# Gate and up projections of a feed-forward half-step: seven block products with nested sums, gathered in PSUM, and a first feature pair by plain products on transposed x

## The chip, the cores and the metric

The kernel runs on 8 cores of one Trainium2 chip, one launch. Every core computes the first feed-forward half-step for all 1,024 tokens, and the later stages for its own 128. The cores do not wait for each other. The metric is the device time of the slowest core in microseconds.

## The reference, cut to what matters

The first line of the layer is the stage that is changed; the rest (mixers, second half-step, final norm) stays as it is.

```
def rmsnorm(x, g):
    y = x * lax.rsqrt(jnp.mean(x * x, axis=-1, keepdims=True) + EPS)
    return y * g
def swiglu(x, w_gate, w_up, w_down):
    return (jax.nn.silu(x @ w_gate) * (x @ w_up)) @ w_down
x = x + 0.5 * swiglu(rmsnorm(x, norm_ffn1[l]), w1_gate[l], w1_up[l], w1_down[l])
```

x is 1024 x 1024 float32 and w_gate and w_up are 1024 x 2816.

## The kernel before

Every float32 operand is split in two: ScalarE writes a high part (`a_w_hi`, `b_hi`), VectorE the low part, which is the operand minus its high part (`a_w_lo`, `b_lo`). A product is then three matmuls on TensorE (`split_product`, lines 89 to 91): high x high, high x low, low x high, each 128 x 128 weights by 512 columns.

`first_half` computes gate and up. The 2,816 features are 11 pairs of 256 (two blocks of 128), so there are 22 matrices s = 2a + m: pair a, m = 0 gate, m = 1 up. A matrix (256 features x 1024 inputs) times x (1024 inputs x 1024 tokens) is cut into 2 x 2 blocks and done by seven block products instead of eight (`PRODUCTS`, Strassen's form). A block product is 4 steps along the inputs of 3 matmuls, 12 matmuls into one PSUM bank; 22 x 7 products make 1,848 matmuls. GpSimd forms the five sums of weight blocks of a matrix (`weight_sum`, `a_w_sum`), whose place the low parts then take. The sums of x blocks (`b_sum`) are formed once. ScalarE copies a product to the blocks that it is the first to reach (`take`, into `gate_acc` and `up_acc`), VectorE adds it to the others, eight adds per matrix, and the products go round eight banks. Then ScalarE does silu on the gate pair, VectorE multiplies it into `up_acc` (L550), GpSimd forms five sums of the result (`sum_act`), and SyncE stores the result and the sums in DRAM for the down projection.

At the start x comes in by rows. ScalarE squares it for the norm, VectorE and ScalarE scale the rows, TensorE transposes them (L595), and ScalarE and VectorE take the transposed tiles from PSUM with the gain.

The order is written out by hand, engine by engine (`sync`, `gpsimd`, `scalar`, `vector`, `tensor`), with semaphores. `SEQUENCE` is the order of the products: pair 0 interleaves gate and up, later matrices run one after the other. In the steady part step (s, n) of ScalarE and VectorE makes the weights of product n of matrix s + 1 and reads product n of matrix s. SyncE loads the raw weights of matrix s + 2 when all weight sums of s are formed and VectorE has written all low parts of s. `second_half` follows without a barrier and starts with the down projection.

Of the kernel before, what the change touches and what calls it, by code (L numbers as in the profile page):

```python
# [25 lines left out]
P = 128  # L26
# [129 lines left out]
PLAN = destinations()
A_SUMS = [n for n, (a, _, _) in enumerate(PRODUCTS) if a[1] is not None]
# [5 lines left out]
SEQUENCE = [(s, n) for n in range(NPROD) for s in range(2)] + [(s, n) for s in range(2, MATS) for n in range(NPROD)]  # L163
PLACE = {sn: i for i, sn in enumerate(SEQUENCE)}


def counted():


    copied, added, whole = {}, {}, {}  # L170
    for s, n in SEQUENCE:
        for block, _, first in PLAN[n]:
            table = copied if first else added
            table[s, n, block] = len(table) + 1
        whole[s] = len(added)
    return copied, added, whole


COPIED, ADDED, WHOLE = counted()
EARLY = 4  # L180

FIRST_NEXT = {4: (0, 1, 2, 3), 5: (4, 5), 6: (6,)}
# [7 lines left out]

ACT_SUMS = (0, 2, 5, 6, 4)
# [3 lines left out]
DIRECT = {n: b[0] for n, (_, b, _) in enumerate(PRODUCTS) if b[1] is None}  # L195


def first_half(nc, mem, x_dram, norm_gain, w_gate, w_up, act_dram, ident, banks, down):

    sem = lambda s: mem.semaphore(f"a_{s}")  # L200
    QK = KD // 2

    place = {0: 7, 1: 23, 5: 39, 2: 55, 3: 71, 4: 87, 6: 103}
    high_at = lambda n: place[n] + 8 * (n == 5)
    low_at = lambda n: place[n] + 8 * (n != 5)
    b_hi = [mem.at(f"b_hi{n}", high_at(n), [P, QK, BANK], F32R) for n in range(NPROD)]
    b_lo = [mem.at(f"b_lo{n}", low_at(n), [P, QK, BANK], F32R) for n in range(NPROD)]  # L210
    b_sum = [mem.at(f"b_sum{n}", low_at(n), [P, QK, BANK]) for n in range(NPROD)]
    h_block = {A11: mem.at("h11", 103, [P, QK, BANK]), A21: mem.at("h21", 111, [P, QK, BANK]),
               A12: mem.at("h12", 39, [P, QK, BANK]), A22: mem.at("h22", 47, [P, QK, BANK])}
    x = mem.at("a_x", 71, [P, TT, D])
    squares = mem.at("a_squares", 39, [P, TT, D])
    acc = [mem.at("gate_acc", 119, [P, 2, 2, BANK]), mem.at("up_acc", 127, [P, 2, 2, BANK])]
    act_sums = mem.at("act_sums", 207, [P, len(ACT_SUMS), BANK])

# [10 lines left out]
    identity_zeroed, identity_made = sem("identity_zeroed"), sem("identity_made")  # L229
    x_loaded = [sem(f"x_loaded{t}") for t in range(TT)]  # L230
    gain_loaded, squared, mean_ready, root_ready = (sem(s) for s in "gain_loaded squared mean_ready root_ready".split())
    rstd_ready, turned = sem("rstd_ready"), sem("turned")
    scaled_by_scalar, scaled_by_vector = sem("scaled_by_scalar"), sem("scaled_by_vector")
    float_by_scalar, float_by_vector = sem("float_by_scalar"), sem("float_by_vector")
    summed_by_pool, summed_by_vector = sem("b_summed_by_pool"), sem("b_summed_by_vector")
    b_high, b_ready = sem("b_high"), sem("b_ready")
    raw_loaded = [sem("gate_loaded"), sem("up_loaded")]
    w_summed = sem("w_summed")
# [6 lines left out]
    act_view = act_dram.rearrange("(a p) (n t) -> a p n t", p=P, n=NPROD)  # L245

# [11 lines left out]
    def sums_through(s, n):  # L258

        rank = A_SUMS.index(n) + 1  # L260
        return 2 * (rank - 1) + s + 1 if s < 2 else s * len(A_SUMS) + rank

    def high_weights(act, s, n):
        a, m = divmod(s, 2)
        left, right, _ = PRODUCTS[n][0]
        if right is None:
            act.wait_ge(raw_loaded[m], 16 * (a + 1))
            source = raw_block(m, left)
        else:
# [12 lines left out]

    def add_blocks(eng, n, done, ks=slice(0, QK)):
        left, right, sign = PRODUCTS[n][1]
        eng.tensor_tensor(b_sum[n][:, ks], h_block[left][:, ks], h_block[right][:, ks], ALU.add if sign > 0 else ALU.subtract)\
           .then_inc(done, 1)

    def float_operand(n):
        left, right, _ = PRODUCTS[n][1]
        return h_block[left] if right is None else b_sum[n]  # L290

    def turned_order(half):

        return list(range(KD)) if half == 0 else list(range(QK, KD)) + list(range(QK))

    def direct_tiles(n):

        part, half = DIRECT[n]
        for k in range(QK):
            kd = part * QK + k  # L300
            yield k, half * KD + turned_order(half).index(kd) + 1, banks[turn_bank(half, kd)], gain[:, kd:kd + 1]

    PIECES = (slice(0, QK // 2), slice(QK // 2, QK))

    def sync(sp):
        def load_x(tiles):
            for t in tiles:
                sp.dma_start(x[:, t, :], x_dram[t * P:(t + 1) * P, :]).then_inc(x_loaded[t], 16)

        load_x(range(4))  # L310
        with nc.allow_non_contiguous_dma(reason="a gain per partition"):
            sp.dma_start(gain[:], norm_gain.rearrange("o (k p) -> p (o k)", p=P)).then_inc(gain_loaded, 16)
        load_weights(sp, 0)
        load_weights(sp, 1)
        load_x(range(4, TT))
        for a in range(PAIRS_F):
            for m in range(2):
                s = 2 * a + m
                if a + 1 < PAIRS_F:

                    sp.wait_ge(w_summed, len(A_SUMS) * (max(s, 1) + 1))
                    sp.wait_ge(w_ready[m], NPROD * (a + 1))
                    load_weights(sp, s + 2)
                if m == 0 and a:
                    store_act(sp, a - 1)

    def gpsimd(pool):

        pool.memset(ident[:], 0.0).then_inc(identity_zeroed, 1)
        pool.wait_ge(identity_zeroed, 1)  # L330
        pool.affine_select(out=ident[:], in_=ident[:], compare_op=ALU.not_equal, fill=1.0, base=0,
                           pattern=[[-1, P]], channel_multiplier=1).then_inc(identity_made, 1)

        def weight_sum(s, n):
            m = s % 2
            left, right, sign = PRODUCTS[n][0]
            if s >= 2:
                pool.wait_ge(product_done, PLACE[s - 2, n] + 1)
            pool.tensor_tensor(w_sum[m][:, n], raw_block(m, left), raw_block(m, right),  # L339
                               ALU.add if sign > 0 else ALU.subtract).then_inc(w_summed, 1)  # L340

        def weight_sums(s):
            pool.wait_ge(raw_loaded[s % 2], 16 * (s // 2 + 1))
            for n in A_SUMS:
                weight_sum(s, n)
                if s % 2 == 0 and s >= 4 and n == A_SUMS[0]:
                    sum_act(s // 2 - 2)
# [10 lines left out]

        for n in A_SUMS:
            for m in range(2):  # L360
                pool.wait_ge(raw_loaded[m], 16)
                weight_sum(m, n)
        pool.wait_ge(float_by_scalar, KD)
        pool.wait_ge(float_by_vector, KD)
        pool.wait_ge(turned, HALVES * KD)
        for ks in PIECES:
            add_blocks(pool, 4, summed_by_pool, ks)
        pool.wait_ge(summed_by_vector, 4)
        for ks in PIECES:
            add_blocks(pool, 5, summed_by_pool, ks)  # L370
        add_blocks(pool, 6, summed_by_pool, PIECES[0])
        for s in range(2, MATS):
            weight_sums(s)
        for a in range(PAIRS_F - 2, PAIRS_F):
            sum_act(a)

    def scalar(act):
        def square(tiles):
            for t in tiles:
                act.wait_ge(x_loaded[t], 16)  # L380
                act.activation(squares[:, t], x[:, t], ACT.Square, accum_out=sumsq[:, t:t + 1]).then_inc(squared, 1)

        def statistics(half):
# [27 lines left out]
        def high_both(n):  # L411
            for s in range(2):
                high_weights(act, s, n)
# [1918 lines left out]
```

## Time and profile before

| what | us |
|---|---|
| timed, median of 2 (1063.93 to 1073.48) | 1068.71 |
| the profiled execution, its own time | 1061.26 |
| its span, slowest core (core 4) | 1059.5 |
| spans of the eight cores | 1045.3 to 1059.5 |
| TensorE busy in the span | 988.6 (93%) |
| VectorE, ScalarE, GpSimd busy | 711.1, 452.4, 419.4 |
| end of the first feed-forward's gate and up products on TensorE | 472.2 |

PE is TensorE's matmuls, PEld its weight loads, DVE VectorE, ACT ScalarE, POOL GpSimd, SP SyncE; L12 is a line of the kernel. Overlapping matmuls each have their own duration, so busy time says where TensorE is idle, and the distance between starts says what a matmul costs.

### The profile page before, as it was taken

What the parts mean: (1) busy time and instruction counts of PE and PEld (TensorE: products, weight loads), DVE (VectorE), ACT (ScalarE), POOL (GpSimd) and SP (SyncE); (2) the same over time, 40 slices, a digit from 0 to 9 for tenths busy, and PEclk for the clock granted to TensorE, in tenths of its full rate; (3) what the DMA queues carried; (4) which work ended last, traced back from release to release, by engine and by line L of the source; (5) the groups of instructions that cost most, each with busy time, mean ns of one, the idle gap of its engine ahead of it and who ended that gap; (6) DMA issues with size and microseconds to landing.
All of it is one profiled execution on the core that took longest, in us unless ns stands there. A gap on an engine that the chain in (4) does not pass through costs nothing. (4 is left out here: it accounts for less than half of the span.)

```text
span 1059.5 us, 12074 instructions; the slowest of 8 cores (1045.3 to 1059.5 us)
## 1 busy us (share of the span) xinstructions
PE 988.6 (93%) x4479; PEld 803.5 (76%) x4479; DVE 711.1 (67%) x872; ACT 452.4 (43%) x683; POOL 419.4 (40%) x218
## 2 busy tenths in 40 slices
PE   3768999999999999998899999999999997899996
PEld 2657888888888888887788888788778887657775
DVE  4887988668667767745777657852688626649753
ACT  6552543342432423332433433632346432467654
POOL 3475876367456556404455214300000005014554
PEclk9899999999999999999899999999999999899999
DMA  7004243323224124179963335002224306997990
GB/s 238 1 1 119 109 150 110 100 90 118 91 90 149 60 94 145 70 239 309 322 181 110 94 104 175 1 1 100 85 80 129 52 1 110 292 311 258 308 318 22
DMA packets 100780, 141.29 MB, mean 133 GB/s; under 512 B 20497, under 2 KB 68818, under 8 KB 99314
## 3 DMA queue, kind: packets, MB, share of 16 engines
q1 hardware_dynamic: 91506, 123.05, 37.3%
q10 hardware_dynamic: 9024, 17.30, 5.3%
q8 instruction: 36, 0.59, 0.2%
q0 software_dynamic: 192, 0.16, 0.1%
q14 instruction: 22, 0.18, 0.0%
HBM read 119.69 MB, written 20.81 MB: 133 GB/s over the span
## 5 line engine op out<-in xcount | busy, mean ns | idle before, releaser
L89 PE MATMUL bank<-b_hi,a_w_hi 128*128 128x512 f32 x616 | 242.6, 394 | 21.8 <-DVE b_lo L521 12.7
L90 PE MATMUL bank<-b_lo,a_w_hi 128*128 128x512 f32 x616 | 241.5, 392 | 0.0
L91 PE MATMUL bank<-b_hi,a_w_lo 128*128 128x512 f32 x616 | 241.4, 392 | 0.0
L89 PEld LDWEIGHTS bank<-b_hi,a_w_hi 128*128 128x128 f32 x616 | 116.7, 189 | 50.5 <-issue 13.0
L91 PEld LDWEIGHTS bank<-b_hi,a_w_lo 128*128 128x128 f32 x616 | 116.7, 189 | 24.5
L90 PEld LDWEIGHTS bank<-b_lo,a_w_hi 128*128 128x128 f32 x616 | 116.7, 189 | 23.8
L89 PE MATMUL bank<-down_hi,act_hi 128*128 128x512 f32 x308 | 122.2, 397 | 8.5 <-DVE down_lo L798 8.1
L90 PE MATMUL bank<-down_lo,act_hi 128*128 128x512 f32 x308 | 121.7, 395 | 0.0
L91 PE MATMUL bank<-down_hi,act_lo 128*128 128x512 f32 x308 | 121.5, 395 | 0.0
L281 DVE TENSOR_TENSOR a_w_lo<-a_w_sum,a_w_hi 128x512 fp32r<-128x512 f32 x110 | 115.9, 1058 | 7.3 <-ACT a_w_hi L274 7.3
L339 POOL TENSOR_TENSOR a_w_sum<-raw_up 128x512 f32<-128x512 f32 x55 | 78.5, 1433 | 105.1 <-PE bank L91 69.1
L774 POOL TENSOR_TENSOR down_sum<-down,down 128x1024 f32<-128x1024 f32 (+1 forms) x30 | 72.4, 2416 | 115.6 <-DVE down_lo L798 104.0
L339 POOL TENSOR_TENSOR a_w_sum<-raw_gate 128x512 f32<-128x512 f32 x55 | 85.8, 1578 | 61.6 <-DMA raw_gate<-w_gate 55.9
L540 DVE TENSOR_TENSOR up_acc<-up_acc,bank 128x512 f32<-128x512 f32 x88 | 58.4, 684 | 57.0 <-PE bank L91 30.0
L2068 POOL TENSOR_TENSOR f_d_lo<-f_down,f_d_hi 128x2048 fp32r<-128x2048 f32 x11 | 58.4, 5306 | 88.9 <-ACT f_d_hi L2080 88.9
L2011 DVE TENSOR_TENSOR f_w_lo<-f_raw,f_w_hi 128x2048 fp32r<-128x2048 f32 x22 | 64.3, 2924 | 25.5 <-ACT f_w_hi L2005 25.5
L426 ACT ACTIVATE up_acc<-bank 128x512 f32<-128x512 f32 x44 | 25.1, 598 | 127.4 <-PE bank L91 109.2
L89 PEld LDWEIGHTS bank<-down_hi,act_hi 128*128 128x128 f32 x308 | 58.9, 191 | 23.2 <-DVE act_lo L794 5.6
L794 DVE TENSOR_TENSOR act_lo<-raw_act,act_hi 128x1024 fp32r<-128x1024 f32 (+1 forms) x42 | 64.9, 1545 | 16.9 <-ACT act_hi L782 16.9
L274 ACT ACTIVATE a_w_hi<-a_w_sum 128x512 fp32r<-128x512 f32 x110 | 62.6, 623 | 14.9 <-POOL a_w_sum L339 14.9
L91 PEld LDWEIGHTS bank<-down_hi,act_lo 128*128 128x128 f32 x308 | 59.0, 191 | 12.5
L90 PEld LDWEIGHTS bank<-down_lo,act_hi 128*128 128x128 f32 x308 | 58.9, 191 | 12.0
(280 smaller groups left out, 1778.5 us busy)
## 6 DMA issues: line engine op xcount, KB each, us to landing
raw_act<-act_scratch ACTq DMA_DIRECT2D x30, 512.0 KB, 4.3
act_scratch<-act_sums SPq DMA_DIRECT2D x11, 1280.0 KB, 4.8
proj_raw<-w_in SPq DMA_DIRECT2D x48, 256.0 KB, 4.9
raw_gate<-w_gate SPq DMA_DIRECT2D x11, 1024.0 KB, 5.4
raw_up<-w_up SPq DMA_DIRECT2D x11, 1024.0 KB, 5.6
f_raw<-w_gate SPq DMA_DIRECT2D x11, 1024.0 KB, 13.3
f_raw<-w_up SPq DMA_DIRECT2D x11, 1024.0 KB, 16.2
f_down<-w_down SPq DMA_DIRECT2D x11, 1024.0 KB, 12.4
```

The source lines that it names most:

```text
L89: pe.matmul(out, w_hi, r_hi, start=first, stop=False)
L90: pe.matmul(out, w_hi, r_lo, start=False, stop=False)
L91: return pe.matmul(out, w_lo, r_hi, start=False, stop=last)
L274: act.activation(w_hi[m][:, n], source, ACT.Copy).then_inc(w_high[m], 1)
L281: dve.tensor_tensor(w_lo[m][:, n], source, w_hi[m][:, n].bitcast(F32), ALU.subtract).then_inc(w_ready[m], 1)
L339: pool.tensor_tensor(w_sum[m][:, n], raw_block(m, left), raw_block(m, right), ALU.add if sign > 0 else ALU.subtract).then_inc(w_summed, 1)
L426: act.activation(acc[m][:, block[0], block[1]], banks[PLACE[s, n] % 8][:], ACT.Copy, scale=float(sign))\
L540: dve.tensor_tensor(part, part, banks[PLACE[s, n] % 8][:], ALU.add if sign > 0 else ALU.subtract)\
L774: pool.tensor_tensor(self.b_sum[rank % self.RING_SUM][:, 0:width], first, second, ALU.add if sign > 0 else ALU.subtract).then_inc(self.sum ...
L794: dve.tensor_tensor(self.a_lo[i][:, 0:width], self.raw_act[k % self.RAW_A][:, 0:width], self.a_hi[i][:, 0:width].bitcast(F32), ALU.subtrac ...
L2011: dve.tensor_tensor(lo, raw, hi.bitcast(F32), ALU.subtract).then_inc(self.w_ready, 1)
L2068: pool.tensor_tensor(d_lo[c % 2][:], weights.down[c % RING][:], d_hi[c % 2][:].bitcast(F32), ALU.subtract)\
```

## The change

The sums are nested now. S1 = A21 + A22, S2 = S1 - A11, S3 = A11 - A21, S4 = A12 - S2 for the weights (four instead of five), T1 to T4 in the same way for x. The products that belong together are added by TensorE in PSUM: 0 and 2 in one bank (group X), 1, 3 and 5 in another (Y), 4 and 6 in a third (Z). Between two of a group the bank is read: ScalarE copies 0 and 0 + 2, VectorE adds the others, five adds per matrix (six in pair 1). The first matmul of a later member of a group waits for that read. Pair 0 is no longer done by block products but by plain ones: two token halves, eight steps along the inputs, four banks, 192 matmuls. x comes in transposed already (`x_t`, made on the way in), so the 64 transposes go. The first half is multiplied with the gain only; its squares are added up and summed over partitions by TensorE, the inverse root is spread to all partitions by a matmul with a diagonal, and VectorE scales the outputs of pair 0 with it afterwards. The second half is normed before use. The x blocks for the block products are normed in the meantime. Pair 1 runs its products in the order 0, 2, 6, 4, 1, 3, 5, gate and up in turn, and all later pairs in the order 0 to 6. ScalarE's queue takes the loads of the first gate weights and the gain. The code from `second_half` on is the same.

```
+S1, S2, S3, S4 = 4, 1, 3, 6
+T1, T2, T3, T4 = 4, 1, 3, 5
+FIRST_ORDER = (0, 2, 6, 4, 1, 3, 5)
+SEQUENCE = [(s, n) for n in FIRST_ORDER for s in (2, 3)] + [(s, n) for s in range(4, MATS) for n in ORDER]
+GROUP = {0: "X", 2: "X", 1: "Y", 3: "Y", 5: "Y", 4: "Z", 6: "Z"}
+group_of = lambda s, n: (s, "V" if s < 4 and n == 6 else GROUP[n])
+def added_product(pe, out, w_hi, w_lo, r_hi, r_lo, first, last):
+    pe.matmul(out, w_hi, r_hi, start=first, stop=False, skip_group_check=True)
+    pe.matmul(out, w_hi, r_lo, start=False, stop=False, skip_group_check=True)
+    return pe.matmul(out, w_lo, r_hi, start=False, stop=last, skip_group_check=True)
...
     def low_weights(dve, s, n):
+        if n == S1:
+            dve.wait_ge(w_summed, SUMMED[s, S2])
+        if n == S2 and s >= 4:
+            dve.wait_ge(w_summed, SUMMED[s, S4])
+        dve.wait_ge(w_high[m], weight_rank(s, n))
...
     def sync(sp):
+        for m in range(2):
+            sp.wait_ge(w_ready[m], 4)
+            load_weights(sp, 2 + m)
+        store_act(sp, 0)
+        for a in range(1, PAIRS_F):
             for m in range(2):
                 if a + 1 < PAIRS_F:
+                    s = 2 * a + m
+                    sp.wait_ge(w_summed, max(SUMMED[s, n] for n in (S1, S2, S3, S4)))
+                    sp.wait_ge(w_ready[m], 4 + NPROD * a)
                     load_weights(sp, s + 2)
...
     def gpsimd(pool):
+        for s in (2, 3):
+            early_s4(s)
+        sum_act(0)
+        for n in (S1, S2, S3):
+            for s in (2, 3):
+                weight_sum(s, n)
+        for s in range(4, MATS):
+            pool.wait_ge(raw_loaded[s % 2], 16 * (s // 2 + 1))
+            for n in (S1, S2, S3, S4):
+                weight_sum(s, n)
+            if s % 2:
+                sum_act(s // 2 - 1)
...
     def vector(dve):
+        for i in range(2):
+            low_sum(T4, i)
+            low_weights(dve, 2 + i, 5)
+        for n in (0, 1):
+            low_weights(dve, 4, n)
+        for s in (2, 3):
+            read(s, 3)
+        for n in (2, 3, 4):
+            low_weights(dve, 4, n)
+        for s in (2, 3):
+            read(s, 5)
+        multiply(1)
...
     def tensor(pe):
+        for kd in range(KD):
+            plain(0, kd)
+            if kd == 5:
+                pe.wait_ge(square_added, KD - 1)
+                for t in range(4):
+                    last = pe.matmul(banks[2][:, t:t + 1], square_sum[:, t * P:(t + 1) * P], ones[:, 0:1], start=True, stop=True)
+            if kd == 6:
+                spread(1, 3)
+        for kd in range(KD):
+            plain(1, kd)
+            if kd == 1:
+                spread(0, 4)
         for s, n in SEQUENCE:
+            previous = before_in_group[s, n]
+            if previous is not None:
+                wait_bank_read(pe, s, previous)
```

Two places in the order of instructions. First VectorE, at the end of the first pair of block products. In the kernel before these are the last low weights of pair 0 (gate, then up), the low parts of the x sum, the adds of the products before, and then the low weights of pair 1:

```order
L281 TENSOR_TENSOR a_w_lo0_113<-a_w_sum0_115,a_w_hi0_111 128x512
L281 TENSOR_TENSOR a_w_lo1_114<-a_w_sum1_116,a_w_hi1_112 128x512
L521 TENSOR_TENSOR b_lo6_92<-b_sum6_99,b_hi6_85 128x1024 x2
L540 TENSOR_TENSOR gate_acc_106<-gate_acc_106,bank0 128x512 x2
L540 TENSOR_TENSOR up_acc_107<-up_acc_107,bank1 128x512 x2
L281 TENSOR_TENSOR a_w_lo0_113<-a_w_sum0_115,a_w_hi0_111 128x512
L281 TENSOR_TENSOR a_w_lo0_113<-raw_gate_109,a_w_hi0_111 128x512
```

All adds of earlier products stand ahead of the first low weight of the next pair. In the changed kernel the same place is the end of pair 1 (a_w_lo0 is gate, a_w_lo1 up; the fourth and fifth rows are products 0 and 1 of pair 2, the sixth and seventh the reads of product 3 of pair 1):

```order
L673 TENSOR_TENSOR b_lo5_91<-b_sum5_96,b_hi5_84 128x1024
L368 TENSOR_TENSOR a_w_lo0_124<-raw_gate_120,a_w_hi0_122 128x512
L673 TENSOR_TENSOR b_lo5_91<-b_sum5_96,b_hi5_84 128x1024
L368 TENSOR_TENSOR a_w_lo1_125<-raw_up_121,a_w_hi1_123 128x512
L368 TENSOR_TENSOR a_w_lo0_124<-raw_gate_120,a_w_hi0_122 128x512
L368 TENSOR_TENSOR a_w_lo0_124<-a_w_sum0_126,a_w_hi0_122 128x512
L686 TENSOR_TENSOR gate_acc_105<-gate_acc_105,bank2 128x512
L686 TENSOR_TENSOR up_acc_106<-up_acc_106,bank3 128x512
L368 TENSOR_TENSOR a_w_lo0_124<-raw_gate_120,a_w_hi0_122 128x512
```

Two low weights of the next pair now stand ahead of the reads of product 3, whose banks product 5 uses again. Second SyncE, the loads up to the third pair; before, with what each waits for:

```order
L249 DMA raw_gate_109<-w1_gate 128x8x256
L249 DMA raw_up_110<-w1_up 128x8x256
L308 DMA a_x_104<-x 128x1024 x4
L249 DMA raw_gate_109<-w1_gate 128x8x256 [waits a_gate_ready,a_w_summed]
L249 DMA raw_up_110<-w1_up 128x8x256 [waits a_up_ready,a_w_summed]
```

and in the changed kernel:

```order
L397 DMA f22_99<-x_t 128x4x512
L320 DMA raw_gate_120<-w1_gate 128x8x256 [waits a_gate_ready]
L320 DMA raw_up_121<-w1_up 128x8x256 [waits a_up_ready]
L325 DMA act_scratch<-up_acc_106 128x1024 [waits a_act_ready]
L327 DMA act_scratch<-act_sums_107 128x2560 [waits a_act_summed]
L320 DMA raw_gate_120<-w1_gate 128x8x256 [waits a_gate_ready,a_w_summed]
L320 DMA raw_up_121<-w1_up 128x8x256 [waits a_up_ready,a_w_summed]
```

The loads of pair 1 wait for the plain weights' low parts alone now; those of pair 2 wait for the last low weights of pair 1 (the second and fourth rows of the changed VectorE piece).

## Rows read from the trace of the kernel before

**Rows 1.** Busy time by stage: stage, PE, PEld, DVE, ACT, POOL, clock, DMA.

```profile
100.00:150.00 50.00, 50.00 (x222) 41.40 (x222) 46.75 (x51) 21.55 (x36) 41.91 (x23) 1.00 0.39 137
```

**Rows 2.** TensorE timeline: start, length, instruction, idle before it and its releaser.

```profile
21.53 0.50 PE L89 MATMUL bank<-b_hi,a_w_hi 128*128 128x512 f32 x1 [2.40 <-DVE a_w_lo L281]
...
74.68 0.47 PE L89 MATMUL bank<-b_hi,a_w_hi 128*128 128x512 f32 x1 [3.84 <-DVE b_lo L521]
...
91.07 0.50 PE L89 MATMUL bank<-b_hi,a_w_hi 128*128 128x512 f32 x1 [3.61 <-DVE a_w_lo L281]
...
472.54 0.47 PE L89 MATMUL bank<-down_hi,act_hi 128*128 128x512 f32 x1 [0.38 <-issue]
```

**Rows 3.** Waits, 0 to 97 us: us in total, times, longest.

```profile
PE bank L89 <- DVE b_lo L521: 12.7, 4, 4.4
PE bank L89 <- DVE a_w_lo L281: 6.7, 3, 3.6
```

**Rows 4.** Timeline of several engines, 77 to 91 us; landing of weight loads.

```profile
77.98 1.29 DVE L281 TENSOR_TENSOR a_w_lo<-a_w_sum,a_w_hi 128x512 fp32r<-128x512 f32 x2
...
78.75 0.38 SPq L249 DMA_DIRECT2D raw_gate<-w_gate  x1
...
87.97 7.58 POOL L339 TENSOR_TENSOR a_w_sum<-raw_gate 128x512 f32<-128x512 f32 x5 [15.98 <-DMA raw_gate<-w_gate]
...
89.27 0.63 ACT L274 ACTIVATE a_w_hi<-a_w_sum 128x512 fp32r<-128x512 f32 x1 [11.51 <-POOL a_w_sum L339]
...
89.93 1.08 DVE L281 TENSOR_TENSOR a_w_lo<-a_w_sum,a_w_hi 128x512 fp32r<-128x512 f32 x1 [6.00 <-ACT a_w_hi L274]
...
DMA to landing us min/median/max: 5.1/5.4/11.0
```

**Rows 5.** VectorE timeline: operations in a row; then its three-input group.

```profile
48.00 2.49 DVE L507 TENSOR_TENSOR b_lo<-h,b_hi 128x512 fp32r<-128x512 f32 x4
50.40 2.35 DVE L285 TENSOR_TENSOR b_sum<-h,h 128x1024 f32<-128x1024 f32 x2
...
75.59 1.28 DVE L540 TENSOR_TENSOR gate_acc<-gate_acc,bank 128x512 f32<-128x512 f32 x2
...
L1306 DVE SCALAR_TENSOR_TENSOR h_lo<-bank,p_gain,h_hi 128x512 fp32r<-128x512 f32 x16 | 10.8, 743 | 6.9 <-ACT h_hi L1173 6.9
```

**Rows 6.** First transfer (ScalarE timeline); a stage of running loads.

```profile
4.36 1.06 ACT L381 ACTIVATE a_squares<-a_x 128x1024 f32<-128x1024 f32 x1 [2.12 <-DMA a_x<-x]
...
10.00:20.00 10.00, 5.81 (x32) 5.60 (x32) 4.50 (x7) 7.11 (x12) 3.28 (x3) 1.00 1.02 328
```

**Rows 7.** GpSimd and VectorE timeline, alone and together; GpSimd's block sums.

```profile
14.22 1.27 POOL L339 TENSOR_TENSOR a_w_sum<-raw_gate 128x512 f32<-128x512 f32 x1 [12.74 <-DMA raw_gate<-w_gate]
...
19.22 1.71 POOL L339 TENSOR_TENSOR a_w_sum<-raw_gate 128x512 f32<-128x512 f32 x1
...
19.73 1.75 DVE L281 TENSOR_TENSOR a_w_lo<-a_w_sum,a_w_hi 128x512 fp32r<-128x512 f32 x1
...
52.67 0.68 DVE L281 TENSOR_TENSOR a_w_lo<-raw_gate,a_w_hi 128x512 fp32r<-128x512 f32 x1
...
211.69 2.85 POOL L355 TENSOR_TENSOR act_sums<-up_acc 128x1024 f32<-128x1024 f32 x1
...
212.80 2.29 DVE L281 TENSOR_TENSOR a_w_lo<-a_w_sum,a_w_hi 128x512 fp32r<-128x512 f32 x1
...
L285 POOL TENSOR_TENSOR b_sum<-h,h x5: 2348/3368/10089, 49.6 to 68.6; 128x1024 f32<-128x1024 f32 x5
```

**Rows 8.** Busy time by stage; the clock is third from the end.

```profile
76.00:78.00 2.00, 2.00 (x6) 1.54 (x5) 2.00 (x5) 1.76 (x2) 0.00 (x0) 0.50 0.00 0
```

**Rows 9.** Timeline of a pair boundary, VectorE and ScalarE.

```profile
205.64 0.69 DVE L540 TENSOR_TENSOR up_acc<-up_acc,bank 128x512 f32<-128x512 f32 x1 [0.83 <-PE bank L91]
206.43 2.69 DVE L550 TENSOR_TENSOR up_acc<-up_acc,gate_acc 128x2048 f32<-128x2048 f32 x1
...
209.22 1.08 ACT L426 ACTIVATE gate_acc<-bank 128x512 f32<-128x512 f32 x2 [9.46 <-DVE up_acc L550]
```

More of the change, by code:

```diff
@@ L167, in counted, with reads_of @@
+READ_BY_SCALAR = (0, 2)
+def reads_of(s, n):
+    return 2 if s < 4 and n == 4 else 1
 def counted():
-    copied, added, whole = {}, {}, {}
+    copied, added, summed = {}, {}, {}
     for s, n in SEQUENCE:
[L172 to L182, printed above, removed]
+        if n in READ_BY_SCALAR:
+            copied[s, n] = len(copied) + 1
+        else:
+            added[s, n] = max(added.values(), default=0) + reads_of(s, n)
+    for s, n in [(s, S4) for s in (2, 3)] + [(s, n) for n in (S1, S2, S3) for s in (2, 3)] \
+            + [(s, n) for s in range(4, MATS) for n in (S1, S2, S3, S4)]:
+        summed[s, n] = len(summed) + 1
+    return copied, added, summed
@@ L292, in turned_order @@
[L292 to L303, printed above, removed]
-    def sync(sp):
[L306 to L316, printed above, removed]
+        m = s % 2
@@ L334, in weight_sum, with add_up @@
+        pool.memset(ones[:], 1.0).then_inc(constants_made, 1)
+        def add_up(out, left, right, op, done):
+            pool.tensor_tensor(out, left, right, op).then_inc(done, 1)
         def weight_sum(s, n):
             m = s % 2
[L336 to L340, printed above, removed]
@@ L369, in gpsimd @@
[L369 to L375, printed above, removed]
-    def scalar(act):
[L378 to L383, printed above, removed]
-            act.wait_ge(mean_ready, half + 1)
+        for s in (2, 3):
+            early_s4(s)
@@ L429, in take_both, with high_normed, read_inverse @@
-        def take_both(n):
-            for s in range(2):
-                take(s, n)
+        def high_normed(half, kd):
+            part, k = divmod(kd, QK)
+            act.wait_ge(normed[half], kd + 1)
+            if half == 0:
+                act.wait_ge(plain_done, 4)
+            act.activation(operand[part, half][0][:, k], block[part, half][:, k], ACT.Copy).then_inc(x_high[half], 1)
+        def read_inverse(half, bank):
+            act.wait_ge(rows_made, 3 - half)
+            act.activation(inverse[half][:], banks[bank][:], ACT.Copy).then_inc(inverse_ready, 1)
@@ new lines, in scalar @@
+        for f in range(2):
+            act.wait_ge(plain_done, 5 + f)
+            act.activation(acc[0][:, f, 1], banks[PLAIN_BANK(1, 0, f)][:], ACT.Silu).then_inc(gate_silu, 1)
+        high_sum(T1, 0)
+        high_sum(T1, 1)
+        read(2, 0)
+        read(3, 0)
+        high_weights(act, 2, S1)
+        high_weights(act, 3, S1)
+        read(2, 2)
+        for i in range(2):
+            high_sum(T2, i)
+        for s in (2, 3):
+            high_weights(act, s, S2)
+        read(3, 2)
@@ L543, in take_both, with low_early, low_plain @@
-        def take_both(n):
-            for s in range(2):
-                take(s, n)
+        def low_early(kd):
+            part, k = divmod(kd, QK)
+            hi, lo = operand[part, 0]
+            dve.wait_ge(x_high[0], kd + 1)
+            dve.scalar_tensor_tensor(out=lo[:, k], in0=block[part, 0][:, k], scalar=gain[:, kd:kd + 1], in1=hi[:, k].bitcast(F32),
+                                     op0=ALU.mult, op1=ALU.subtract).then_inc(x_ready[0], 1)
+        def low_plain(m, j):
+            dve.wait_ge(w_high[m], j + 1)
+            dve.tensor_tensor(plain_chunk(m, j, w_lo[m]), plain_raw(m, j), plain_chunk(m, j, w_hi[m]).bitcast(F32), ALU.subtract)\
+               .then_inc(w_ready[m], 1)
@@ new lines, in vector @@
+        low_weights(dve, 2, 6)
+        low_weights(dve, 3, 6)
+        for i in range(2):
+            sum_blocks(T1, i)
+        for i in range(2):
+            sum_blocks(T2, i)
+        low_sum(T1, 0)
+        low_weights(dve, 2, S1)
+        low_sum(T1, 1)
+        low_weights(dve, 3, S1)
+        for s in (2, 3):
+            read(s, 6)
+        for i in range(2):
+            sum_blocks(T3, i)
+        for i in range(2):
+            sum_blocks(T4, i)
+            low_sum(T2, i)
+            low_weights(dve, 2 + i, S2)
@@ L588, in vector @@
                 down.low(dve, 1)
-            take(s, n)
+            if n in GOES:
+                read(s, n)
             if m == 1 and n == NPROD - 1:
@@ L639, in tensor @@
             last.then_inc(product_done, 1)
     def wait_bank(pe, bank):
[L643 to L648 removed]
+        wait_bank_read(pe, *LAST_IN[bank])
     down.act_stored = act_stored
```

669 lines of the change are left out of this document (400 added, 269 removed).

## Prediction

> **What bounds the kernel now.** I read the busy time by stages first. From 100 us on TensorE is busy for every microsecond of the first feed-forward stage [rows 1], its matmuls spaced evenly: the first matmul of feature pair 1 starts at 91.07, the first of the down projection at 472.54 after 0.38 idle [rows 2], and 1,680 lie between, so one takes (472.16 - 91.07) / 1680 = 0.2268 us. A block product is 12 of them, 2.72 us; a pair (14 products) 38.1 us. Neither the 8 adds per matrix on VectorE nor the sums on GpSimd show there, so fewer of them are worth nothing by themselves. The idle time of TensorE lies ahead of 91 us, where it waits for VectorE's low parts [rows 3]: it first multiplies at 21.53, stops for 3.84 us before 74.68 and for 3.61 before 91.07 [rows 2]. So I follow the chip to one point that both kernels pass, **the first matmul of feature pair 2**. Before it is 91.07 + 38.1 = **129.2 us**. From there both have nine pairs of 38.1 us and the same code, so a shift there is the shift at the end.
>
> **How pair 1 gets its weights before.** VectorE writes the last low part of pair 0 at about 78.6; SyncE then issues the loads at 78.75; GpSimd starts its first sum at 87.97; one sum, one ScalarE high part and one VectorE low part later TensorE starts, at 91.07 [rows 4]. A load of 1 MB lands 5.4 us after its issue in the median, 9.2 here, where two go out together and all cores load at once.
>
> **The head, term by term.** Prices: 512 wide on VectorE 2.49 / 4 = 0.62, from PSUM as well; 1,024 wide 2.35 / 2 = 1.17; the three-input form 0.743 long, which in a row is 0.68 [rows 5]. ScalarE's high part 0.63 [rows 4].
>
> Start: the first 512 KB landed at 4.36 and a running load moves 328 GB/s [rows 6], 0.80 us for a quarter megabyte, so data flow from 4.36 - 1.6 = 2.8. The first up quarter is the sixth on the two queues: 2.8 + 4.8 = 7.6. High and low part make it 8.9, and the first plain step ends at 8.9 + 6 x 0.2268 = 10.2. The five loads that ScalarE now issues (0.38 each, as SyncE's [rows 4]) and its table load lie under that transfer; without it they would cost 3 us. Steps 2 to 7 take 2.72 each, since six VectorE operations and squares per two steps (4 us) fit in 5.4: step 7 ends at 10.2 + 16.3 = 26.5. The four tiny sums over partitions and the spreading matmul are shown by no row; between two and six matmuls of 0.2268, 0.5 to 1.4, and I take 1.3, near the upper end, since each of them starts only when VectorE has ended a step of its own: 27.8. ScalarE reads the inverse, and VectorE's norms of the second half start at 28.5.
>
> From there VectorE is the one that is waited for. Its queue up to the low part of block product 5 of the gate matrix of pair 1 (call its end **L**) holds: 16 norms x 0.68 = 10.9; 16 low parts of x x 0.62 = 9.9; 13 low weights 8.1; 18 operations of 1,024 (two scalings, one product, eight sums of x blocks, seven low parts of them) 21.1; ten reads of PSUM 6.2. Together 56.2. It waits once, about 3.2, for the inverse of the first half, which TensorE spreads only after two steps of the second half.
>
> **GpSimd beside it.** Three early sums for each matrix, three activation sums and six weight sums now fall into this stretch. What they do to VectorE: a sum alone takes 1.27; where both engines work from SBUF, a GpSimd sum takes 1.71 and the VectorE operation beside it 1.75 instead of 0.68; beside an activation sum of 2.85 it takes 2.29 [rows 7]. They take turns. So each weight sum adds 1.73 - 0.62 = 1.1 to VectorE and each large activation sum 2.2: 12 x 1.1 + 2 x 2.2 + 1.1 = 18.7. If nothing is lost, 0. That a sum can also start while VectorE reads PSUM or waits for ScalarE takes some of it back; I take 17, near the upper end, because nearly all of VectorE's operations there have two SBUF operands.
>
> The Trainium skill (SBUF — State Buffer, section SBUF: two separate sides) says that VectorE and GpSimd share one port pair as an exclusive lock, so that whichever starts first holds it for the whole instruction. By that rule the 18.7 stands and L is 107; without it L would be 88. The pair of 1.71 and 1.75 agrees with it; one block sum of 10.09 us [rows 7] shows that GpSimd can be the one kept out.
>
> L = 28.5 + 56.2 + 3.2 + 17 = **105** (88 to 107).
>
> **The wait that the change adds.** SyncE's load of pair 2's gate weights waits for that low part (the order section shows it). Behind L on VectorE stand the low weights of products 0 and 1 of pair 2, and only then the two reads of product 3; and product 5 adds into the bank of product 3, so TensorE can't go on without them. Low weight 1 waits for the sum S4 too, whose place it takes: so all four GpSimd sums, one after the other since they are nested, stand in the chain. L + load 7.3 (5.4 to 9.2) + 4 sums x 1.27 + low weight 0.68 + read 0.69 + 0.2 of handing over = 105 + 14.0 = **119**. TensorE ends product 3 at about 106 and stands for 13 us. Two products of 2.72 follow: 124.4. The clock: after the wait of 3.84 before 74.68 the records show 0.50 of full speed [rows 8], the 1.2 GHz level, at which a matmul takes twice its 0.2268. If 3 to 6 us behind a wait of 13 pass so, half of it, 1.5 to 3, is lost. I add 2.6: pair 2 starts at **127.0**, 2.2 us earlier than before.
>
> **Later pairs, costed at nothing.** A product that adds in PSUM needs the one before it in its bank read within one product, 2.72 us. ScalarE's copy of product 0 follows VectorE's multiplication: in the trace product 6 is done at 205.6, the multiplication ends at 209.1, a copy of 0.6 ends at 209.8 [rows 9], and product 2 begins at 205.6 + 5.44 = 211.0: covered by 1.2. Product 1 is read after two low weights: 209.8 + high 0.63 + low 0.68, with one GpSimd turn to 212.6, read by 213.3; product 3 begins at 213.8: covered by 0.5. The 24 more matmuls of plain products (5.4 us) and the transposes that go are already in the head.
>
> **The sum.** The profiled execution took 1061.26 (span 1059.5); minus 2.2 it is 1059. The timed median is 1068.71, 7.4 above it; I put the forecast there: 1066.5, **1067** rounded. About 2%, 21 us, is what a measurement of this kernel can tell from no change.
>
> **Rivals.**
> A: GpSimd's sums cost VectorE little. For it: PSUM reads and waits leave gaps, and the one case of 10.09 where GpSimd lost. Against it: the turns in [rows 7]. Then L is 88, the load 5.4, no slow clock: 88 + 12.1 + 5.4 = 105.5, a gain of 23.7, 1045. With half of it, L 97 and 1.6 of slow clock, 116, a gain of 13, 1056.
> B, slower than before: the one-product slack is missed at each pair's start. If two activation sums take their turns ahead of the read of product 1, it ends at 213.3 + 2.2 = 215.5, 1.7 after product 3 should begin; nine pairs cost 15.6, and with the gain of 2.2 that is 1068.7 + 13.4 = 1082. It decides against the change from 0.25 us a pair, 0.75 more delay than in the sum. For it: such turns are in the trace; against it: VectorE stands ready in between and takes the next turn.
> C: VectorE is never late and the head is TensorE's own: 8.9 + 360 x 0.2268 + 1.3 = 91.8, a gain of 37, 1031. VectorE's 56.2 and the load behind L speak against it.
>
> **How the numbers follow.** The forecast, with L from 101 to 107, has 0.66; A 0.18, half of it beyond 2%; B 0.12, half of it beyond 2%; C 0.04. The range leaves out C, the fast end of A and the slow end of B, and takes in the load's bounds (-1.9, +1.9) and the slow clock's (-2.6): 1048 to 1078. Faster by over 2%: 0.09 + 0.04 = 0.13; slower 0.06; within 2% 0.81.
>
> **What would show it.** In the changed profile: the first plain matmul near 7 to 9 us; norms from 28.5; the last low weight of the gate matrix of pair 1 at 105, SyncE's load right behind it; a TensorE wait of over 8 us ahead of product 5 of pair 1 whose releaser is VectorE's read; pair 2 from 127; no idle TensorE from there to the down projection. It is wrong if L lies before 95, if that wait is under 4 us, or if TensorE stops at the pairs' starts.

## Result and the profile after

The changed kernel takes **1.0144 times the time before (1.0111 to 1.0178)**, median 1075.58 us of 12 runs against 1062.2 of 10. Its profiled execution took 1071.94 (span 1070.2) against 1061.26. Some executions have one die, or both, at a lower granted clock and are longer; the ratio leaves them out, and the table of the experiments has no time where all were so. The prediction had 2 us less and no measurable change; it is 1.4% slower. In the two profiled executions the end of the gate and up stage moved by 11.35 us and the whole by 10.7.

TensorE's timeline of the changed kernel, answering to [rows 2]: start, length, instruction, idle before it.

```profile
10.17 0.76 PE L89 MATMUL bank<-b_hi,a_w_hi 128*128 128x512 f32 x1 [10.17 <-DVE a_w_lo L616]
...
83.31 0.76 PE L222 MATMUL bank<-b_hi,a_w_hi 128*128 128x512 f32 x1 [14.60 <-ACT product L521]
...
129.52 0.77 PE L222 MATMUL bank<-b_hi,a_w_hi 128*128 128x512 f32 x1 [9.84 <-DVE a_w_lo L368]
...
133.07 0.46 PE L224 MATMUL bank<-b_hi,a_w_lo 128*128 128x512 f32 x1
...
148.67 0.47 PE L222 MATMUL bank<-b_hi,a_w_hi 128*128 128x512 f32 x1 [3.56 <-DVE gate_acc L686]
...
483.89 0.47 PE L89 MATMUL bank<-down_hi,act_hi 128*128 128x512 f32 x1 [0.38 <-issue]
```

83.31 is product 2 of pair 1, 129.52 product 5, 148.67 product 3 of the gate matrix of pair 2. The first matmul comes 11.4 us earlier than before, the first of the down projection 483.89 - 472.54 = 11.35 later. Behind the wait of 9.84 eight matmuls take 3.55 us (129.52 to 133.07; the granted clock is 0.50 there, the 1.2 GHz level), 16 more 0.2268 each: **pair 2 starts at 136.8**, 7.6 later than before's 129.2, and the stop of 3.56 makes it 11.2. From 148.67 to the down projection no idle follows.

TensorE's waits to 160 us, answering to [rows 3], and stages (PE, clock, DMA share, GB/s), to [rows 1, 8]:

```profile
PE bank L222 <- ACT product L521: 14.6, 1, 14.6
PE bank L222 <- DVE a_w_lo L368: 10.3, 2, 9.8
PE bank L89 <- DVE a_w_lo L616: 10.2, 1, 10.2
PE bank L222 <- DVE gate_acc L686: 6.3, 2, 3.6
...
80.00:90.00 10.00, 6.69 (x18) 0.56 0.31 131
...
120.00:130.00 10.00, 0.48 (x1) 0.65 0.40 133
...
150.00:450.00 300.00, 300.00 (x1325) 1.00 0.28 100
```

The longest wait, 14.6, names ScalarE's copy of product 0. ScalarE's timeline there:

```profile
68.01 1.06 ACT L574 ACTIVATE gate_acc<-bank 128x512 f32<-128x512 f32 x2
79.41 1.06 ACT L512 ACTIVATE b_hi<-b_sum 128x1024 fp32r<-128x1024 f32 x1 [10.33 <-DVE b_sum L668]
81.62 1.06 ACT L512 ACTIVATE b_hi<-b_sum 128x1024 fp32r<-128x1024 f32 x1 [1.16 <-DVE b_sum L668]
82.58 1.06 ACT L521 ACTIVATE product<-bank 128x512 f32<-128x512 f32 x2
```

Product 0 was done by 69; the copies stand behind two high parts that wait for VectorE's first block sums. VectorE and GpSimd there, answering to [rows 7], then VectorE without GpSimd:

```profile
72.67 3.43 DVE L368 TENSOR_TENSOR a_w_lo<-a_w_sum,a_w_hi 128x512 fp32r<-128x512 f32 x2
76.02 5.57 DVE L668 TENSOR_TENSOR b_sum<-f,f 128x1024 f32<-128x1024 f32 x2
...
72.83 2.72 POOL L456 TENSOR_TENSOR act_sums<-up_acc 128x1024 f32<-128x1024 f32 x1 [18.62 <-DVE a_warm L761]
75.51 2.78 POOL L457 TENSOR_TENSOR act_sums<-up_acc 128x1024 f32<-128x1024 f32 x1
...
97.69 2.35 DVE L668 TENSOR_TENSOR b_sum<-f,f 128x1024 f32<-128x1024 f32 x2
```

The same two block sums take 5.57 beside GpSimd's sums and 2.35 alone. The load chain, answering to [rows 4]: VectorE, SyncE, ScalarE, GpSimd, VectorE.

```profile
113.90 0.68 DVE L368 TENSOR_TENSOR a_w_lo<-raw_gate,a_w_hi 128x512 fp32r<-128x512 f32 x1
...
114.68 0.38 SPq L320 DMA_DIRECT2D raw_gate<-w_gate  x1
...
121.62 0.63 ACT L358 ACTIVATE a_w_hi<-raw_gate 128x512 fp32r<-128x512 f32 x1 [13.03 <-DMA raw_gate<-w_gate]
...
125.80 1.26 POOL L421 TENSOR_TENSOR a_w_sum<-raw_gate,a_w_sum 128x512 f32<-128x512 f32 x1
...
127.09 1.74 DVE L368 TENSOR_TENSOR a_w_lo<-a_w_sum,a_w_hi 128x512 fp32r<-128x512 f32 x1 [3.60 <-POOL a_w_sum L421]
128.75 0.67 DVE L686 TENSOR_TENSOR gate_acc<-gate_acc,bank 128x512 f32<-128x512 f32 x1
129.34 0.67 DVE L686 TENSOR_TENSOR up_acc<-up_acc,bank 128x512 f32<-128x512 f32 x1
```

L is 114.6, and the chain behind it is link for link the predicted one: product 5 starts at 129.52, 0.1 behind the end of the read that starts at 128.75, though its row names the low weight ahead of that read. (In the order of the changed VectorE, above, the low weights 0 and 1 of pair 2 are the fifth and sixth rows and the reads of product 3 the seventh and eighth.) The start of VectorE's norms (35.48) with ScalarE's last row square ahead of it, and VectorE's queue at the start of pair 2, answering to [rows 9]:

```profile
31.05 1.04 ACT L544 ACTIVATE x_rows<-x_rows 128x1024 f32<-128x1024 f32 x1
...
32.29 0.17 DVE L630 TENSOR_SCALAR a_meansq<-a_sumsq 128x4 f32<-128x4 f32 x1 [3.54 <-ACT x_rows L544]
...
35.48 0.75 DVE L644 SCALAR_TENSOR_TENSOR f<-f,a_gain,inverse 128x512 f32<-128x512 f32 x1 [0.60 <-ACT inverse L506]
...
137.76 2.29 DVE L695 TENSOR_TENSOR up_acc<-up_acc,gate_acc 128x2048 f32<-128x2048 f32 x1
139.97 0.68 DVE L368 TENSOR_TENSOR a_w_lo<-raw_gate,a_w_hi 128x512 fp32r<-128x512 f32 x1
140.58 2.89 DVE L368 TENSOR_TENSOR a_w_lo<-a_w_sum,a_w_hi 128x512 fp32r<-128x512 f32 x1
143.38 2.87 DVE L368 TENSOR_TENSOR a_w_lo<-raw_up,a_w_hi 128x512 fp32r<-128x512 f32 x1
146.18 1.75 DVE L368 TENSOR_TENSOR a_w_lo<-a_w_sum,a_w_hi 128x512 fp32r<-128x512 f32 x1
147.85 0.67 DVE L686 TENSOR_TENSOR gate_acc<-gate_acc,bank 128x512 f32<-128x512 f32 x1
```

Low weights of 2.9, in turn with the next activation sums, stand ahead of the read of product 1 at 147.85, and product 3 waits 3.56 for it.

### The profile page after: what moved, and what is told of

It is laid out like the page before. It is cut to its first block and busy times, and to the rows that moved or that the text cites. A ratio compares the mean times of both kernels' runs of the same rounds, so it can differ in the third digit from the quotient of the medians.

```text
span 1070.2 us, 11870 instructions; the slowest of 8 cores (1054.1 to 1070.2 us)
## 1 busy us (share of the span) xinstructions
PE 984.2 (92%) x4451; PEld 798.6 (75%) x4451; DVE 691.1 (65%) x827; ACT 425.6 (40%) x639; POOL 352.4 (33%) x188
## 5 line engine op out<-in xcount | busy, mean ns | idle before, releaser
L222 PE MATMUL bank<-b_hi,a_w_hi 128*128 128x512 f32 x560 | 220.9, 394 | 31.8 <-ACT product L521 14.6
L223 PE MATMUL bank<-b_lo,a_w_hi 128*128 128x512 f32 x560 | 220.2, 393 | 0.0
L224 PE MATMUL bank<-b_hi,a_w_lo 128*128 128x512 f32 x560 | 220.1, 393 | 0.0
L368 DVE TENSOR_TENSOR a_w_lo<-a_w_sum,a_w_hi 128x512 fp32r<-128x512 f32 x80 | 98.8, 1237 | 47.4 <-ACT a_w_hi L358 42.7
L224 PEld LDWEIGHTS bank<-b_hi,a_w_lo 128*128 128x128 f32 x560 | 106.5, 190 | 22.2
L1028 DVE TENSOR_TENSOR act_lo<-raw_act,act_hi 128x1024 fp32r<-128x1024 f32 (+1 forms) x42 | 64.9, 1546 | 16.8 <-ACT act_hi L1016 16.8
L90 PEld LDWEIGHTS bank<-down_lo,act_hi 128*128 128x128 f32 x308 | 58.3, 189 | 11.8
L89 PE MATMUL bank<-w_hi,h_hi 128*128 128x512 f32 x160 | 63.2, 395 | 1.7 <-DVE w_lo L1288 1.7
L521 ACT ACTIVATE up_acc<-bank 128x512 f32<-128x512 f32 x19 | 11.3, 597 | 131.5 <-PE bank L224 131.5
L686 DVE TENSOR_TENSOR up_acc<-up_acc,bank 128x512 f32<-128x512 f32 x47 | 32.3, 687 | 47.2 <-PE bank L224 47.2
L91 PE MATMUL bank<-w_hi,h_lo 128*128 128x512 f32 x160 | 62.4, 390 | 0.0
L90 PE MATMUL bank<-w_lo,h_hi 128*128 128x512 f32 x160 | 62.3, 389 | 0.0
```

Source lines behind the costliest of these rows:

```text
L89: pe.matmul(out, w_hi, r_hi, start=first, stop=False)
L90: pe.matmul(out, w_hi, r_lo, start=False, stop=False)
L91: return pe.matmul(out, w_lo, r_hi, start=False, stop=last)
L222: pe.matmul(out, w_hi, r_hi, start=first, stop=False, skip_group_check=True)
L223: pe.matmul(out, w_hi, r_lo, start=False, stop=False, skip_group_check=True)
L224: return pe.matmul(out, w_lo, r_hi, start=False, stop=last, skip_group_check=True)
```

## Experiments

The experiments ran on three chips, A to C. They are compared in the head, the stretch ahead of pair 2, by positions:

- **P3**, the start of product 3 of pair 1, and **M1**, the start of the multiplication that ends pair 1, both counted from the core's first matmul (P3 is the median and M1 the mean of the eight cores; for e10 of cores 0, 1, 6 and 7, since cores 2 to 5 had a granted clock of 0.82 to 0.84 up to 130 us and reached P3 at 107.9 to 111.5).
- **M2**, the start of the multiplication that ends pair 2 (mean of the cores with a mean granted clock above 0.965; of cores 0 to 3 on B).

One kernel on two chips differs by up to 1.4 us in P3, 1.7 in M1 and 2.6 in M2 (changed and e0, e7 and e11); steps no larger than that are read only within a chip. On B the time is the median span of cores 0 to 3, on C the ratio.

| kernel | chip | P3 | M1 | M2 | time |
|---|---|---|---|---|---|
| before | profile | | | 166.3 | 1 |
| changed | profile | 101.8 | 126.6 | 178.6 | 1.0144 |
| e1 copies first | A | 100.4 | 125.7 | | |
| e2 reads first | A | 102.9 | 126.8 | | |
| e3 early load | A | 108.0 | 124.8 | | |
| e5 all three | A | 103.1 | 120.1 | | |
| e0 changed | B | 102.6 | 128.3 | 181.2 | 1077.5 (before 1067.7) |
| e8 no activation sums | B | 103.0 | 128.7 | 181.5 | 1080.7 |
| e6 boundary | B | 102.6 | 116.9 | 166.4 | 1065.4 |
| e7 start | B | 100.9 | 114.5 | 164.0 | 1064.7 |
| e9 no sums, copies first | C | 98.4 | 124.3 | | 1.0188 (1.0166 to 1.0209) |
| e10 boundary, copies behind | C | 105.3 | 118.8 | 168.6 | 1.0127 (0.993 to 1.0324) |
| e11 as e7 | C | 99.5 | 113.6 | 163.5 | 0.9961 (0.9885 to 1.0037) |
| e12 as e7, no sums | C | 94.7 | 108.3 | 157.7 | |

**e1, copies of product 0 first.**

```diff
+        read(2, 0)
+        read(3, 0)
         high_sum(T1, 0)
         high_sum(T1, 1)
-        read(2, 0)
-        read(3, 0)
```

> Edit: in ScalarE's queue the two copies of product 0 of pair 1 out of PSUM stand ahead of the two high parts of the first sums of x blocks (T1). In the changed kernel product 2 waits 14.6 us for these copies (it starts at 83.31), and they stand behind high parts that wait for VectorE's T1 sums. Theory V (VectorE's queue sets the end of the head): the wait at product 2 goes, but nearly as much stands again ahead of product 4, whose T1 low part VectorE writes at about 88; only the waits of VectorE for products 6 (0.5 and 2.0 us) go, so the last low part of the gate matrix comes at 112 instead of 114.6 and the whole is 2 to 3 us faster than the changed kernel: 1.012 times the time before. Rival T (each wait of TensorE is time lost for good): 14.6 us faster, 1.001 times the time before.

The wait of 14.6 went, and another stood ahead of product 4, here 6.52:

```profile
90.27 0.79 PE L222 MATMUL bank<-b_hi,a_w_hi 128*128 128x512 f32 x1 [6.52 <-DVE a_w_lo L368]
```

VectorE no longer waited for product 6, and P3 came 1.4 us earlier than in the changed kernel's profile (2.2 earlier than in e0): V, not T, whose 14.6 did not come. TensorE's longest wait was worth 2 us at most, little more than two chips differ.

**e2, reads of product 3 first.**

```diff
+        for s in (2, 3):
+            read(s, 3)
         for n in (0, 1):
             low_weights(dve, 4, n)
-        for s in (2, 3):
-            read(s, 3)
```

> Edit: in VectorE's queue the two reads of product 3 of pair 1 stand ahead of the low weights 0 and 1 of pair 2. In the changed kernel TensorE waits 9.84 us ahead of product 5 until 129.52, since the reads stand behind low weights that wait for the load issued at 114.7. Theory C (the chain through the load is what the last wait costs): product 5 follows product 3 at 120 without a stop and at full clock, pair 2 starts at 125 to 126 instead of 136.8, and 9 to 10 us are gained: 1.005 times the time before. Rival L (the load itself sets the start of pair 2, whatever the order of the reads): the stop moves to the first products of pair 2, whose weights 1 and 2 need the sums of GpSimd that end at 126.9; 3 us or less are gained, 1.012.

Product 5 ran without a stop, and the stop moved to pair 2, 1.92 + 7.25 for the 9.84:

```profile
130.37 0.55 PE L222 MATMUL bank<-b_hi,a_w_hi 128*128 128x512 f32 x1 [1.92 <-DVE a_w_lo L368]
141.06 0.76 PE L222 MATMUL bank<-b_hi,a_w_hi 128*128 128x512 f32 x1 [7.25 <-ACT gate_acc L521]
```

L in its outcome; the second wait is another chain than L's: copy, multiplication, SiLU and the reads of product 5, which stand behind five low weights.

**e3, early load.** Weight 5 right behind weight 6 on ScalarE and VectorE, and:

```diff
-                    sp.wait_ge(w_ready[m], 4 + NPROD * a)
+                    sp.wait_ge(w_ready[m], 8 if a == 1 else 4 + NPROD * a)
...
```

> Edit: the high and low part of weight 5 of pair 1, the last that reads the raw block, stand right behind weight 6 on ScalarE and VectorE, and SyncE's loads of pair 2 wait for it and for the third sums of GpSimd alone; the products keep their order. In the changed kernel the loads go out at 114.7 and 116.4; here at 91 and 93. Theory C: they land by 100, the wait of 9.84 us ahead of product 5 shrinks to 2 us or less (GpSimd's sums S3 and S4 of pair 2 still need the place of product 3's weight, free at 117), product 5 starts at about 121, and 8 us are gained: 1.007 times the time before. Rival G (GpSimd's sums of pair 2 now come beside VectorE's last 15 us ahead of pair 2 and take turns with it): the last low part comes 3 to 5 us later and the gain is 3 to 5 us, 1.010.

The wait ahead of product 5 shrank to 2.38, nearly as C has it, so the chain through the load was what it waited for. But P3 came 5.4 us later than in e0: two low weights more stand ahead of the T1 sums, so the copies of product 0 came later still and VectorE waited for product 6. M1, behind both, came 1.8 us earlier than in the changed kernel's profile and 3.5 earlier than in e0: a gain, of G's size; what kept it under C's 8 is not shown. The load moved and the queue paid for more than half of it.

**e5, the three together.**

> The three edits together: copies of product 0 ahead of the T1 high parts, reads of product 3 ahead of the low weights of pair 2, loads of pair 2 as soon as the raw blocks are read. Theory V with C: nothing is left but VectorE's queue. Its last low part comes at about 112, product 5 of the gate matrix runs from there, pair 2 starts at 122 to 123 instead of 136.8, and 14 us are gained: 1061, the time before, ratio 1.000. Rival T (TensorE's waits add up: 14.6 and 9.84 and slow clock): 25 to 28 us gained, ratio 0.988. Rival S (the start of pair 2 has its own bound, the activation sums of GpSimd beside the low weights, 3.56 us of stop so far): the stop grows and only 8 us are gained, 1.007.

P3 fell back from the 108.0 of e3 to 103.1: with the copies first the early weight 5 costs far less. M1 came 6.5 to 8.2 us earlier than in the changed kernel's two runs, and on core 4 stops of 2.20 and 3.18 were left at the start of pair 2. That is S's size and S's place, not the 14 of V with C.

**e0, e8, e6, e7.**

> The changed kernel itself, unedited, as the measure for the three others of this call: 1.0144 times the time before by the first measurement (1.0111 to 1.0178).

On these four cores 9.8 us over the kernel before, somewhat less than the 11.8 to 18.9 first measured.

```diff
     def sum_act(a):
+        if a == 0:
+            return
...
```

> Edit: GpSimd's three sums of the activations of pair 0 are left out, and the activations themselves are stored in their places (this leaves part of the computation out); all else is the changed kernel. It takes away a part of what GpSimd costs VectorE: two sums of 2.8 us and one of 2.2 stand at 72.8 to 80.5 in the changed kernel, beside low parts of 1.7 and block sums of 2.8 instead of 0.68 and 1.2. Theory V (VectorE's queue sets the start of pair 2, and turns with GpSimd are part of it): VectorE gains 2 x 2.2 + 1.1 = 5.5 us there, the last low part of the gate matrix of pair 1 comes at 109 instead of 114.6, and the kernel is 5 to 6 us faster than the changed one, about 1.009 times the time before. Rival A (GpSimd's sums cost VectorE little, since they fall into its gaps or only change places with the six weight sums that follow): 2 us or less, 1.0125.

No gain at all: the number is A's, the reason is not. VectorE's timeline on core 0:

```profile
67.83 6.78 DVE L659 TENSOR_TENSOR b_lo<-f,b_hi 128x512 fp32r<-128x512 f32 x4
...
79.38 2.35 DVE L676 TENSOR_TENSOR b_sum<-f,f 128x1024 f32<-128x1024 f32 x2
...
94.69 0.69 DVE L694 TENSOR_TENSOR gate_acc<-product,bank 128x512 f32<-128x512 f32 x1 [7.21 <-PE bank L224]
97.41 0.69 DVE L694 TENSOR_TENSOR up_acc<-product,bank 128x512 f32<-128x512 f32 x1 [2.03 <-PE bank L224]
```

The weight sums, now earlier, stretched the low parts at 68 to 76 (6.78 for four, 2.49 in e0), so the block sums began 4.9 us later than on core 0 of e0; but they took 2.35 for 5.57 and what follows them was not stretched, and VectorE had its T1 work done 4.9 us earlier, at 87.5 instead of 92.4, as V has it. Then it stood 9.2 us for products 6, held up by the copies on ScalarE, which came no earlier than in e0.

> Edit: the three edits of the run before, and at the boundary of pairs 1 and 2 the reads of product 5 stand behind low weights 1 and 2 of pair 2 instead of behind 4, the multiplication behind low weight 3, SiLU ahead of high part 4, and the read of product 1 of pair 2 ahead of the low weights of its up matrix. In the run with three edits TensorE still stood 2.2 us for the copy of product 0 of pair 2, which waits for the multiplication, and 3.2 us for the read of product 1 of pair 2, which stood behind low weights that took turns with the activation sums. Theory S (these stops are queue order alone): both go, 5 us less than with three edits, 13 us less than the changed kernel: 1.002 times the time before. Rival V (VectorE has so much to do there that another operation is late instead): 2 us or less beyond the three edits, 1.005.

```diff
-        for n in (2, 3, 4):
-            low_weights(dve, 4, n)
-        for s in (2, 3):
-            read(s, 5)
+        read(2, 5)
+        low_weights(dve, 4, 2)
+        read(3, 5)
+        low_weights(dve, 4, 3)
         multiply(1)
...
```

M2 fell by 14.8 and the span by 12.1 against e0, 13 expected: S, though a stop of 1.5 was left ahead of product 3 of pair 2. The multiplication on core 0 of e0 and of e6:

```profile
180.63 2.71 DVE L695 TENSOR_TENSOR up_acc<-up_acc,gate_acc 128x2048 f32<-128x2048 f32 x1
...
166.99 2.71 DVE L697 TENSOR_TENSOR up_acc<-up_acc,gate_acc 128x2048 f32<-128x2048 f32 x1
```

The shift of the change is gone, by the order of the queues and one load that is let go earlier.

```diff
+            if j < 3:
+                square_early(2 * j)
+                square_early(2 * j + 1)
         for t in range(4):
             act.wait_ge(rows_loaded[t // 2], 16)
...
         find_root(1)
-        find_root(0)
+        square_early(6)
+        square_early(7)
...
-            if kd == 1:
+            if kd == 0:
                 pe.wait_ge(moved, 1)
                 spread(0, 4)
...
```

> Edit: all of the kernel with the boundary, and the start: ScalarE squares the rows of the second half ahead of the last two squares of the first half, which go into a later tiny sum on TensorE; the inverse of the first half is spread one step earlier; VectorE norms seven blocks of the second half before it turns to the first half. In the changed kernel the norms start at 35.5, behind the row squares that end at 32.2, and VectorE waits 2.9 us for the inverse of the first half. Theory V: the norms start at 33, the wait of 2.9 goes, all of VectorE's queue to pair 2 comes 4 to 5 us earlier, and so does the end: 17 us less than the changed kernel, 0.998 times the time before. Rival D (the second half of x, whose transfer ends at about 32, or TensorE's own plain steps set the start): 1 to 2 us beyond the boundary kernel, 1.001.

P3 1.7 and M2 2.4 earlier than e6, 0.7 at the end: D's size, not V's. The norms started at 32.4 on core 0, but over all cores only 0.9 earlier after the first matmul than in e6. The wait of 2.93 for the inverse went and left waits of 0.27 and 0.90 there; three small operations for that inverse, some 1.0, came into the stretch in its place, and the operations lengthened beside GpSimd's early sums took 18.2 instead of 17.7. So from the first norm to the T1 sums it is 44.3 us instead of 45.1. A norm alone and one beside such a sum, in e11:

```profile
37.91 0.75 DVE L649 SCALAR_TENSOR_TENSOR f<-f,a_gain,inverse 128x512 f32<-128x512 f32 x1
...
40.17 1.79 DVE L649 SCALAR_TENSOR_TENSOR f<-f,a_gain,inverse 128x512 f32<-128x512 f32 x1
```

**e9 to e12.**

> Edit: the changed kernel with both single edits, the activation sums of pair 0 left out on GpSimd (activations stored in their places, a part of the computation left out) and the copies of product 0 of pair 1 ahead of the T1 high parts. Alone the first gave nothing: VectorE was 5 us earlier with its T1 work and then waited 7.2 and 2.0 us for products 6, which start late because product 2 waits for the copies; alone the second gave 1 to 2 us. Theory W (two chains of nearly one length, VectorE's queue with GpSimd's turns in it, and the copies behind the T1 high parts, so that a cut in one alone shows the other): together they take 8 us or more off the last low part of the gate matrix and off the multiplication that ends pair 2. Rival A (GpSimd's turns cost VectorE little): no more than the copies alone, 2 us.

P3 4.2 us earlier than e0, where one edit gave nothing and the other 2 at most: two chains, as W says, at half its size. The weight sums took turns in the activation sums' place: the T1 sums started 71.3 us after the first matmul, 66.8 in e0. The time does not show it: on core 4 the load behind L took 8.3 us instead of 6.9, and the granted clock of all cores stood at 0.79 to 0.81 through pair 2.

> Edit: the kernel with the boundary mended, but the copies of product 0 of pair 1 again behind the T1 high parts as in the change. Theory W: TensorE waits some 15 us ahead of product 2, VectorE waits for products 6 in its turn, and pair 2 ends 3 to 5 us later than with the copies first. Rival: the copies matter no more than in the single edit, 1 us.

TensorE waited 15.78 ahead of product 2 on core 4, and VectorE for products 6, as W has it. But M2 came 2.2 us later than in e6 and P3 2.7: between the rival's 1 and W's 3 to 5, and about what the copies gave in the single edit. That they matter more with the boundary mended is not shown.

> The kernel with boundary and start mended, unedited, for its time: 0.997 times the time before on undisturbed cores, by the last run (1064.7 against 1067.7 in the median of the undisturbed die); the multiplication that ends pair 2 at 164, against 166 in the kernel before.

The mended kernel is level with the one before (the interval holds 1), 1.8% under the changed one by the two ratios.

> Edit: the kernel with boundary and start mended, without GpSimd's activation sums of pair 0 (activations stored in their places, a part of the computation left out). Theory V (with the stops mended VectorE's queue is the bound, GpSimd's turns in it): 5 us less than with the sums, the multiplication that ends pair 2 at 159. Rival P (TensorE's own products from the third sum on are the bound by now): 1 us or less.

P3 4.8 and M2 5.8 earlier than e11, and its fastest execution took 1053.5 us, e11's 1058.2: V. With the queues mended, GpSimd's three activation sums come through at the price that the prediction gave them, 2 x 2.2 + 1.1.

## Why the prediction was wrong

Point by point, by its own sum:

- **Start**, the step that failed most: norms from 28.5, measured 35.48, **+7.0**. The first plain step was to end at 10.2; its first matmul came only at 10.17 (ScalarE got the first gate quarter at 8.67 and the up quarter at 9.76, not at 7.6), so that all 12 matmuls were still to run and not the last six, eight of them in 3.55 us, and it ended near 14.6. That is 4.4. The other 2.6: the tiny sums held TensorE from 28.28 to 29.79, and from 32.65 to 34.81 it waited for the spread and did it, together 3.7 for the 1.3 of the prediction. The spread waited because ScalarE's row squares, which the prediction did not queue behind the squares of the first half, ended at 32.2.
- **VectorE's queue**: 56.2 of work and 17 of GpSimd's turns. Busy from 35.48 to 114.58 were 73.00 us, so GpSimd's share was 16.8 (17.7 if the excess of each lengthened operation is added up): right. The Trainium skill (SBUF — State Buffer, section SBUF: two separate sides) describes the port pair of the two engines as an exclusive lock that is held for the whole instruction; 5.57 against 2.35 for the same two sums agrees.
- **"It waits once, about 3.2"** failed: 6.1. It waited 2.93 for the inverse, 0.51 behind ScalarE, and 0.52 + 2.03 for products 6, held by the 14.6 of the copies (with the copies first, in e1, it waited for neither). The prediction never followed ScalarE's queue past the T1 high parts.
- **L = 105** was 114.6, from 7.0 - 0.2 + 2.9: beyond its range of 88 to 107.
- **The wait that the change adds**: L + 14.0, measured 129.52 - 114.58 = 14.9. Mechanism and size were right; TensorE stood 9.84 of it and not 13, since product 3 was late too. Two products and the slow clock: 8.0, measured 7.3. No row stood behind the 3 to 6 us of slow clock; it was 3.55 us behind this wait, a loss of 1.8.
- **Later pairs at nothing**: right from 148.67 on; the first boundary cost 3.56. That is rival B's mechanism, activation sums ahead of the read of product 1, once and not nine times, where VectorE comes late out of the head. (The 212.6 in that paragraph does not follow from the terms that it names, 209.8 + 0.63 + 0.68 and a turn of 1.1, which give 212.2; the miss does not hang on it.)

So, from the forecast's gain on, in the order of this list, -2.2 + 7.0 - 0.2 + 2.9 + 0.9 - 0.7 + 3.6 = 11.3, measured 11.35. Rival A fell with the 73.0 us of busy time, C with VectorE's waits and the stops behind L. Shown by runs: the chain behind L (e2, e3) and the stops at the boundary (e2, e5, e6), the coupling of copies and GpSimd's turns (e8, e9; not e10), the price of the turns (e12). The start was only partly shown: e7 won back some 2 us of the 7.0 in the head, and the transfers in it were not varied.

## What to carry to other kernels

When work moves to another engine's queue, follow that queue to its next instruction for which somebody else waits: here two copies on ScalarE, behind high parts that had time, held TensorE and through it VectorE. Do not add up an engine's waits: taking away the longest, 14.6 us, gave 2 at most, while putting copies, reads and loads ahead of work that has time, at all places together, gave 12. Where two chains have nearly one length, an edit of one alone can read as "no effect" (e8) and still be worth its price once the other is cut (e12).

## What the runs showed of the hardware

TensorE's first matmuls behind a stop took 0.43 us each and not 0.2268: eight behind the wait of 9.84 and twelve behind the one of 14.6 (83.31 to 88.56), at a granted clock of 0.50, the 1.2 GHz level. The very first eight of the kernel took as long (10.17 to 13.72), where the record has a granted clock of 1.00; the prediction set this price for the wait alone.

A GpSimd sum lengthens the VectorE operations that meet it: a norm took 1.79 instead of 0.75, a 1,024-wide sum 2.79 instead of 1.17. When the activation sums were left out (e8), the weight sums came earlier and met other operations, and four low parts took 6.78 instead of 2.49.
